# Reordering the attention stage of a fused two-block kernel: what fills TensorE between the heads

**Profiler page.** One profiled execution on the slowest core, in us unless ns is written; L12 is line 12 of the kernel. 1 busy time (PEld: TensorE's weight loads), 2 busy tenths in 40 slices (PEclk: granted clock), 3 DMA queues, 4 the chain that ended last, 5 costly groups with the idle time before them and its releaser, 6 DMA issues.

```text
span 2116.3 us, 43501 instructions
## 1 busy us (share of the span) xinstructions
PE 1947.1 (92%) x18926; PEld 1505.0 (71%) x18926; DVE 1265.0 (60%) x1871; ACT 881.6 (42%) x1297; POOL 69.3 (3%) x102
## 2 busy tenths in 40 slices
PE   5999799999999999689999999999887599999997
PEld 2677566766776676478888888887765378888885
DVE  5662177777777777554555545455656667777532
ACT  3242245545546455343322222345336555444321
POOL 2000000000000000000000000000001000000000
PEclk8999999999999999889999999999999799999998
DMA  3224310111111100043222332332110032232331
GB/s 116 78 80 134 104 51 29 40 44 40 34 39 40 44 29 20 2 167 104 100 93 97 100 100 91 99 97 73 60 35 26 5 104 92 99 100 96 92 94 68
DMA packets 50443, 154.12 MB, mean 73 GB/s; under 512 B 8400, under 2 KB 10704, under 8 KB 49744
## 3 DMA queue, kind: packets, MB, share of 16 engines
q1 hardware_dynamic: 50112, 149.26, 21.7%
q10 hardware_dynamic: 144, 2.10, 0.3%
HBM read 145.04 MB, written 6.29 MB: 72 GB/s over the span
## 4 chain that ended last, share of the span: by engine, by line
PE 50%; DVE 4%; ACT 2%; issue 1%; DMA 0%; POOL 0%; POOLq 0%; ACTq 0%; DVEq 0%
PE bank L1397 15%; PE bank L1398 14%; PE bank L1396 14%; PE bank L1484 1%; PE bank L1485 1%; PE bank L1486 1%; PE bank L1521 0%; ACT w_hi L1603 0%; DVE room L2114 0%; DVE room L2081 0%; PE bank L1504 0%; PE bank L1565 0%; PE bank L1556 0%; PE bank L1467 0%; DVE w_lo L148 0%
## 5 line engine op out<-in xcount | busy, mean ns | idle before, releaser
L1603 ACT ACTIVATE w_hi<-raw 128x1024 fp32r<-128x1024 f32 (+2 forms) x200 | 202.9, 1016 | 515.1 <-PE bank L1398 467.6
L1396 PE MATMUL bank<-h_hi,w_hi 128*128 128x512 f32 x896 | 349.9, 391 | 0.1
L1397 PE MATMUL bank<-h_lo,w_hi 128*128 128x512 f32 x896 | 348.6, 389 | 0.0
L1398 PE MATMUL bank<-h_hi,w_lo 128*128 128x512 f32 x896 | 348.6, 389 | 0.0
L148 DVE TENSOR_TENSOR w_lo<-raw,w_hi 128x1024 fp32r<-128x1024 f32 (+2 forms) x200 | 234.3, 1173 | 166.8 <-ACT w_hi L1603 166.3
L1397 PEld LDWEIGHTS bank<-h_lo,w_hi 128*128 128x128 f32 x896 | 168.2, 188 | 35.7 <-issue 0.7
L1396 PEld LDWEIGHTS bank<-h_hi,w_hi 128*128 128x128 f32 x896 | 168.2, 188 | 35.7 <-issue 0.7
L1398 PEld LDWEIGHTS bank<-h_hi,w_lo 128*128 128x128 f32 x896 | 168.2, 188 | 35.0
L141 PE MATMUL bank<-xg_hi,g_hi 128*128 128x512 f32 x256 | 103.5, 404 | 25.3 <-DVE xg_lo L148 17.1
L1396 PE MATMUL bank<-y_hi,w_hi 128*128 128x512 f32 x256 | 101.0, 395 | 12.9 <-DVE y_lo L148 12.9
L670 ACT ACTIVATE swapT<-invT 64x256 f32<-64x256 f32 x160 | 66.4, 415 | 105.7 <-DVE invT L1128 57.5
(11 more groups left out here) (359 smaller groups left out, 4089.4 us busy)
## 6 DMA issues: line engine op xcount, KB each, us to landing
raw<-in_w_conv SPq DMA_DIRECT2D x64, 512.0 KB, 3.2
raw<-in_w_up SPq DMA_DIRECT2D x44, 512.0 KB, 3.3
raw<-in_w_out SPq DMA_DIRECT2D x32, 512.0 KB, 3.8
raw<-in_w_in SPq DMA_DIRECT2D x20, 512.0 KB, 3.3
g_raw<-in_w_g SPq DMA_DIRECT2D x16, 512.0 KB, 3.3
g_raw<-in_w_r SPq DMA_DIRECT2D x16, 512.0 KB, 3.8
w_k<-in_w_k SPq DMA_DIRECT2D x16, 512.0 KB, 3.3
w_v<-in_w_v SPq DMA_DIRECT2D x16, 512.0 KB, 3.5
```

Of the source, the lines that this page charges most:

```text
L1396: pe.matmul(to, whi, hi, start=begin, stop=False)
L1397: pe.matmul(to, whi, lo, start=False, stop=False)
L1398: last = pe.matmul(to, wlo, hi, start=False, stop=end)
L1603: act.activation(w_hi[:, g % RING, 0:width], raw[:, g % RAW, 0:width], ACT.Copy).then_inc(S("whi"), 1)
```

**Old kernel.**

| what | us |
|---|---|
| median of the timed runs | 2124.29 |
| the profiled execution, its own time | 2118.11 |
| its span | 2116.3 |
| PE busy in the span | 1947.1 (92%) |
| DVE busy in the span | 1265.0 (60%) |
| ACT busy in the span | 881.6 (42%) |

**Task.**

```python
def second_block(x, ...):
    h = rmsnorm(x, norm1_g)
    xa, ya, sq, sk, sv, dq, dk, dv = split(h @ w_in)
    out_a = rg_lru(causal_dwconv(xa), ...) * gelu(ya)      # a linear recurrence over tokens
    out_b = stick_breaking(sq, sk, sv)                     # 4 heads, causal
    out_c = diff_attention(dq, dk, dv, ...)                # 4 heads, two softmaxes each
    x = x + concatenate([out_a, out_b, out_c]) @ w_out
    ...                                                    # norm, gated feed-forward, norm

def stick_breaking(q, k, v):       # for each block of 128 queries
    z = q @ k.T * scale
    log_1m = where(earlier, log_sigmoid(-z), 0)
    tail = reverse_cumsum(log_1m) - log_1m
    return where(earlier, exp(log_sigmoid(z) + tail), 0) @ v

def diff_attention(q, k, v, lam):  # for each block of 128 queries
    p = softmax(q1 @ k1.T * scale + bias) - lam * softmax(q2 @ k2.T * scale + bias)
    return rmsnorm(p @ v, g_sub) * (1 - lam_init)

def rg_lru(xa, ...):
    r, i = sigmoid(xa @ w_r + b_r), sigmoid(xa @ w_i + b_i)
    log_a = -8 * r * softplus(-lam)
    a = exp(log_a);  u = sqrt(-expm1(2 * log_a)) * (i * xa)
    return scan(h = a * h + u)
```

**Change tried.** The in stage makes six groups instead of four, the first two being the inputs of recurrence 0 (`x` 0 and `y` 0). The items are put in another order and the steps are spread anew: the recurrence's last part is done in the third head (n = 2), and the output projection's first half runs from the end of the third head over all places of the fourth. In each head the stick-breaking tail sums go ahead of the differential scores. The reciprocals of the four blocks are made in one instruction. ScalarE is told to load the table set that holds both the logarithm and the exponential, ahead of the waits of the norm factors, of the recurrence's last part and of each head's stick-breaking.

```diff
-    HEAD = [8, 10, 12, 14]
-    ITEMS = [("x", 0), ("y", 0), ("v", 0), ("w", 0), ("v", 1), ("w", 1),
-             ("x", 1), ("g", 0), ("y", 1), ("q", 9), ("q", 11), ("q", 13), ("g", 1), ("q", 15),
-             ("x", 2), ("y", 2), ("x", 3), ("g", 2), ("y", 3), ("g", 3)]
+    HEAD = [("x", 0), ("y", 0), ("q", 8), ("q", 10), ("q", 12), ("q", 14)]
+    ITEMS = [("v", 0), ("g", 0), ("w", 0), ("v", 1), ("w", 1), ("x", 1), ("y", 1),
+             ("q", 9), ("g", 1), ("q", 11), ("x", 2), ("y", 2), ("q", 13), ("x", 3),
+             ("g", 2), ("q", 15), ("y", 3), ("g", 3)]
     ITEMS += [("o", n) for n in range(DC)]
-    LRU_AT = {1: [(0, 0)], 7: [(0, 1)], 8: [(0, 2)], 9: [(0, 3)], 10: [(1, 0)], 12: [(1, 1)], 13: [(1, 2)], 14: [(1, 3)],
-              15: [(2, 0)], 17: [(2, 1)], 18: [(2, 2)], 19: [(3, 1)]}
-    LRU_ALONE = {(2, 6): [(2, 3), (3, 0)], (3, 0): [(3, 2)], (3, 1): [(3, 3)]}
+    LRU_AT = {1: [(0, 1)], 2: [(0, 2)], 3: [(0, 3)], 6: [(1, 0)], 8: [(1, 1)], 9: [(1, 2)], 10: [(1, 3)], 11: [(2, 0)],
+              14: [(2, 1)], 15: [(2, 2)], 16: [(3, 0)], 17: [(3, 1)]}
+    LRU_ALONE = {(2, 1): [(2, 3)], (2, 5): [(3, 2)], (2, 6): [(3, 3)]}
-    STEPS = [(5, 3, 4, 4, 8, 5, 4, 15, 0, 0), (6, 4, 5, 5, 9, 6, 6, 6, 5, 0), (6, 3, 4, 5, 8, 8, 0, 0, 2, 0),
-             (0, 0, 0, 0, 4, 4, 4, 4, 4, 12)]
+    STEPS = [(12, 4, 3, 3, 4, 5, 4, 5, 10, 0), (8, 5, 5, 5, 5, 6, 5, 5, 6, 0), (10, 4, 4, 0, 2, 0, 0, 0, 4, 0),
+             (3, 2, 2, 3, 3, 3, 3, 3, 2, 4)]
 ...
             def in_stage():                                   # TensorE
-                for k in range(4):
-                    unit(AT["in2"] + k, bank[k][:, :], of(h), range(DC), True, True, "h2_lo" if k == 0 else None)
+                for k in range(len(HEAD)):
+                    need(pe, S("copied"), k - 3)
+                    unit(AT["in2"] + k, bank[k % 4][:, :], of(h), range(DC), True, True, "h2_lo" if k == 0 else None)
 ...
                 for n in range(4):                            # TensorE, attention
                     fill(n, 0)
+                    pe.wait_ge(S("spm"), 2 * n + 2)
+                    ...                                       # the tail sums, moved up
+                    t.then_inc(S("tail_mm"), 1)
+                    fill(n, 1)
                     for b in range(TB):
                         ...                                   # scores of the differential head
                         t.then_inc(S("d_mm"), 1)
-                        fill(n, 1 + b)
-                    pe.wait_ge(S("spm"), 2 * n + 2)
-                    ...                                       # the tail sums
-                    fill(n, 5)
+                        fill(n, 2 + b)
 ...
             def factor(tag, name, to):                        # ScalarE
+                act.preload_act_table_set(LOG_EXP)
 ...
                 else:                                         # lru, part 3
+                    act.preload_act_table_set(LOG_EXP)
                     act.wait_ge(S("one_minus"), n + 1)
 ...
-                if (n, s_) == (3, 2):
+                if (n, s_) == (2, 7):
                     for k in range(4):
                         whole(k)
 ...
                 def size(n):
                     act.wait_ge(S("z_mm"), n + 1)
                     need(act, S("logw"), n)
+                    act.preload_act_table_set(LOG_EXP)
                     act.activation(za, zs, ACT.Abs).then_inc(S("zabs"), 1)
 ...                                                           # Exp and Ln of za now follow in size()
             def inputs(kind, n, from_):                       # VectorE, taken out of behind()
                 dve.tensor_tensor(xy[:, 2 * (kind == "y") + n % 2, :], from_[:, :], rs[:, 1, :], ALU.mult)\
                     .then_inc(S("copied"), 1)
 ...
             def attention():                                  # VectorE
                 for n in range(4):
+                    dve.wait_ge(S("sb_ln"), n + 1)
+                    ...                                       # sp_, ex and the mask, moved up from block 0
+                    diagonal(sp_, "spm")
                     behind(n, 0)
+                    dve.wait_ge(S("tail_mm"), n + 1)
+                    dve.tensor_tensor(ex, ex, zs, ALU.add).then_inc(S("sum"), 1)
+                    behind(n, 1)
                     for b in range(TB):
                         ...                                   # differential scores and their maxima
+                        if b == 3:
+                            dve.wait_ge(S("w"), n + 1)
+                            diagonal(ex, "wm")
+                        behind(n, 2 + b)
+                    dve.wait_ge(S("dexp"), 8 * n + 8)
+                    dve.reciprocal(ds_[:, 3, :, :], ds_[:, 1, :, :]).then_inc(S("drec"), 1)
```

More of the change, by code:

```diff
@@ L1221, in dense_phase @@
     LRUCH = 4
+    LOG_EXP = "natural_log_exp_and_others"
     GELU = float(np.sqrt(2.0 / np.pi))
@@ L1260, in dense_phase @@
                "x": lambda n: [n], "y": lambda n: [4 + n], "o": lambda n: []}
-    stage("in2", [ins["w_in2"][k] for k in HEAD])
+    stage("in2", [ins["w_in2"][columns[kind](n)[0]] for kind, n in HEAD])
     stage("items", [w for kind, n in ITEMS for w in ([ins["w_out3"][n, :, 0:4 * P]] if kind == "o" else
@@ L1434, in in_stage @@
             def in_stage():
-                for k in range(4):
-                    unit(AT["in2"] + k, bank[k][:, :], of(h), range(DC), True, True, "h2_lo" if k == 0 else None)
+                for k in range(len(HEAD)):
+                    need(pe, S("copied"), k - 3)
+                    unit(AT["in2"] + k, bank[k % 4][:, :], of(h), range(DC), True, True, "h2_lo" if k == 0 else None)
                     if k == 0:
                         totals("out2")
-                pe.wait_ge(S("copied"), 4)
+                pe.wait_ge(S("copied"), len(HEAD))
             def between():
@@ L1500, in scores @@
                     hp = rows[n % 2]
-                    pe.wait_ge(S("copied"), 4 if n < 2 else evacuated(ITEMS.index(("q", 11))))
+                    pe.wait_ge(S("copied"), len(HEAD) if n < 2 else evacuated(ITEMS.index(("q", 11))))
                     need(pe, S("sum"), n)
@@ L1511, in attention @@
                     fill(n, 0)
+                    pe.wait_ge(S("spm"), 2 * n + 2)
+                    for i in range(TB - 1, -1, -1):
+                        at = ZAT[i]
+                        t = pe.matmul(zs[:, at:at + N(i)], C["minus_after"], sp_[:, at:at + N(i)], start=True,
+                                      stop=(i == TB - 1), skip_group_check=True)
+                        for j in range(i + 1, TB):
+                            t = pe.matmul(zs[:, at + (j - i) * P:at + N(i)], C["minus_all"],
+                                          sp_[:, ZAT[j]:ZAT[j] + N(j)], start=False, stop=(j == TB - 1),
+                                          skip_group_check=True)
+                    t.then_inc(S("tail_mm"), 1)
+                    fill(n, 1)
                     if n == 2:
@@ L1666, in lru @@
                 if part == 0:
-                    act.wait_ge(S("copied"), evacuated(ITEMS.index(("y", n))))
+                    act.wait_ge(S("copied"), evacuated(ITEMS.index(("y", n))) if n else 2)
                     need(act, S("ix"), n)
@@ L1693, in in_stage @@
             def in_stage():
-                for k in range(4):
+                for k in range(len(HEAD)):
                     split(AT["in2"] + k + RING)
+                    if k == 2:
+                        lru(0, 0)
                     if k == 0:
@@ L1720, in behind @@
                     lru(n_, part)
-                if (n, s_) == (3, 2):
+                if (n, s_) == (2, 7):
                     for k in range(4):
                         whole(k)
-                if (n, s_) == (3, 5):
+                if (n, s_) == (3, 1):
                     act.wait_ge(S("sb_out"), 2)
@@ L1735, in size @@
                     need(act, S("logw"), n)
+                    act.preload_act_table_set(LOG_EXP)
                     act.activation(za, zs, ACT.Abs).then_inc(S("zabs"), 1)
-                size(0)
-                for n in range(4):
-                    hp, op = rows[n % 2], rows[1 - n % 2]
                     act.wait_ge(S("zabs"), n + 1)
@@ L1744, in attention @@
                     act.activation(za, za, ACT.Ln, bias=one[:, 0:1]).then_inc(S("sb_ln"), 1)
+                size(0)
+                for n in range(4):
+                    hp, op = rows[n % 2], rows[1 - n % 2]
                     behind(n, 0)
+                    act.wait_ge(S("sum"), n + 1)
+                    act.activation(ex, ex, ACT.Exp).then_inc(S("w"), 1)
+                    behind(n, 1)
                     for b in range(TB):
@@ L2002, in channels, with inputs @@
                                          op0=ALU.mult, op1=ALU.mult).then_inc(S("copied"), 1)
+            def inputs(kind, n, from_):
```

(40 more changed lines are left out.)

**Outcome.** Change in run time: +1.3%.

The changed kernel takes 2151.11 us (median of four runs, 2149.57 to 2153.37) against 2122.28 us before (four runs, 2119.84 to 2130.24). The ratio is 1.0129 with a 95% interval of 1.0104 to 1.0153: it is slower by 1.0 to 1.5%. The profiled execution took 2149.57 us, its span is 2147.8 us. PE is busy 1960.8 us (91%), DVE 1264.2 us (59%), ACT 867.6 us (40%).

What follows compares the result with a forecast made beforehand. TensorE, busy 92%, was taken to set the end; gains were to come from its idle time and low clock around the heads. 25 - 14 + 8 = 19 us gave 2105 us, 8 times in 10 between 2084 and 2122.

Steps and rivals of the forecast that it cites:

- the tail sums come off the end of the chain: End of each head: the tail sums leave the chain, one reason given for about 8 us less idle time.
- the other 33 us of idle time: TensorE's idle time from 1420 to 1750 us outside the fourth head's 21.4 us hole; to shrink by about 8 us.
- The fourth head's hole: 1650 to 1680 us, TensorE idle 21.4 us; output steps should all but close it, about 25 us back with the clock.
- 28 output steps of three matmuls of about 0.41 us, 34 us of work: Fourth head: the output projection work said to fill TensorE's empty places there.
- The third head's new hole: Third head, places 3 to 7 with two steps: 14 us of new idle time on TensorE.
- The clock: Fourth head's hole, granted clock 0.50 to 0.57: its 8.6 us of matmuls would take about 4 us less at full clock.
- The table loads: Each head: one 1.28 us table load leaves the chain, counted within the 8 us of shrinking idle time.
- The way to the other side that was named: Third head's hole as long as the old one, TensorE's bank waits some 3 us a head: near 2136 us; slower 0.11.

**Why the prediction was wrong.**

**What happened.** The change made the kernel slower by 1.3% because it put the tail sums of the stick-breaking head ahead of the differential scores. They had been what TensorE did, together with 8 to 16 steps of the other matmuls (a step is one of the pieces into which the projections that fill the gaps are cut), while VectorE and ScalarE turned the last scores into weighted probabilities. That chain took 11 to 18 us before and 9 to 17 us after; after the change only 0 to 6 steps stand beside it, and TensorE's wait ahead of the transposes of the probabilities rose from 12.8 to 40.2 us. With the old order alone put back on all three engines, the changed kernel took 2132.59 instead of 2151.11 us and that wait was 19.2 us; with the new order alone put into the kernel before, it went from 2123.76 to 2159.36 us. With twelve of the changed kernel's steps moved to between the last scores and the transposes (and VectorE's other work there behind the probabilities, which alone gave 2149.15 us) it took 2139.09 us. The old order brings three engines' work back at once, so the reciprocals of the softmaxes, made in one instruction behind the last exponential, move with it; that instruction waits 0.9 us for the exponential in the first head and not at all in the others, and isn't the cause.

**The step that failed: "the tail sums come off the end of the chain", and the other 33 us of idle time "should shrink by about 8".** The prediction took the tail sums for a link in the chain that ends a head. They were a link: without them, and with what else moved in it, the chain became 8.6 us shorter over all four heads. But they were its cover too: TensorE had work there while the other engines did theirs, and the idle time grew instead of shrinking. The prediction had no loss at all in the first two heads; they became 17.7 and 11.4 us longer, as much as the whole measured loss (28.8 us). TensorE's wait for the evacuation of the differential scores did fall, but by less (30.6 to 16.8 us).

**The fourth head's hole: right in direction, too large.** The prediction let output steps fill 21.4 us of idle time in the fourth head, and with the clock let 25 us come back. The hole closed as one stretch, but the fourth head became shorter by 10.0 us. With the old order put back it was 16.0 us shorter than before, so some 6 us of what is missing are the order's. The step that was mis-sized is "28 output steps of three matmuls of about 0.41 us, 34 us of work". 0.41 us is the recorded length of one matmul, and these lengths overlap: where TensorE does nothing else, at a granted clock of 1.00, matmuls of this size start 0.23 us apart. From the kernel before, 38 of them without a gap:

```profile
1449.78 0.39 PE L1397 MATMUL bank<-h_lo,w_hi 128*128 128x512 f32 x1
1450.01 0.39 PE L1398 MATMUL bank<-h_hi,w_lo 128*128 128x512 f32 x1
...
1458.17 0.39 PE L1398 MATMUL bank<-h_hi,w_lo 128*128 128x512 f32 x1
```

A step of three is then 0.68 us, and the 28 steps are 19 us, estimated from that stretch. TensorE had little more than half the filling there that the sum gave it. The Trainium skill (page "Perfetto Trace Analysis", section "Tensor Engine Instruction (MATMUL, LD_WEIGHTS)") says that the end of a matmul in a trace is estimated from its size and not observed; the trace fits that, with records of 0.39 us that start 0.23 us apart.

**The third head's new hole: about right.** Forecast were 14 us of new idle time in the third head. It became 3.9 us longer with 14 steps fewer, which are 9.5 us by the same rate: 13 us together. Its idle time rose by 12.5 us, and still by 10 us with the old order put back.

**The clock: the wrong sign.** Forecast were 4 us back at full clock from the fourth head. There it rose from 0.78 to 0.85, but it is 0.82 to 0.86 in every head, where the other three had 0.91 to 1.00. PE is busy 205.75 us in the heads against 203.39 us, with 16 steps less, which are 10.9 us by the same rate: by this estimate the matmuls that stayed took 13 us longer, beside 20.6 us more idle time (53.0 to 73.6 us). So the two column groups that now go ahead of the heads start them 10.1 us later and gave no busy time back in them.

**The table loads: a term that could not come.** One 1.28 us load a head was to leave the chain. But in each head's stick-breaking the change puts the load behind ScalarE's wait for the scores, so it only moved from ahead of the logarithm to ahead of the absolute value, and from the end of that wait to the end of the logarithm the first head takes 5.2 us in both kernels. What went are loads elsewhere: 13 from 1440 us to the end of the fourth head, where there were 24. With the loads of the change alone, the kernel before kept its time: the ratio is 1.0006 (0.9988 to 1.0025). The Trainium skill (page "ScalarE: Activation LUTs", section "Table sets: the hidden batching unit") says that one set holds both the logarithm and the exponential; the trace agrees: in the first head the stick-breaking's exponential and logarithm now run behind one load of 1.28 us, where the kernel before has a load between the two.

**The way to the other side that was named** was the third head's hole, and some 3 us a head in which VectorE evacuates the items late, 2136 us. Only the end was like it: the waits came ahead of the transposes, 6 to 13 us a head, and those at the items' banks were 4.9 us in all.

**What stays open.** With the old order and nearly the old steps in the first two heads the changed kernel still took 2129.20 us, some 7 us over the kernel before (ratio 1.0034, 1.0019 to 1.0048). Where it lies is seen with the old order alone put back: there PE's idle time in the heads is as before the change (53.3 us against 53.0), and PE is busy 205.55 us against 203.39 us with 16 steps less, at a granted clock of 0.82 to 0.93. What is left is matmuls that take longer, and not a wait. The six units, the items' order and the third head's empty places were not tried apart, so what lowers the clock stays open.

**What to carry to other kernels.**

Before matmuls are moved to an earlier place, ask what the other engines do while they run: work that looks like a link at the end of a stage may be the cover of a chain beside it, and then something of the same length has to take its place. A schedule of steps fits one order of the chains; when the order changes, count anew, at each wait, the time that the waited-for chain needs and the TensorE time that stands beside it. Take the time of a step from how far apart matmuls start in a fully busy stretch, and not from the mean length of one record. Before a load counts as ahead of a wait, look in the code or the trace on which side of the wait it stands.

**What was not expected of the hardware.**

In the changed kernel the granted clock was 0.66 in a stretch of 10 us in which PE was busy 10.00 us, right behind a wait of only 0.9 us; the kernel before had 1.00 through the same wait and the scores behind it. The kind of matmul that follows doesn't explain it. In the changed kernel the clock was 0.64 already in the 1.40 us of small matmuls ahead of its first 256-column ones; and when the kernel before had only its tail sums put first, the clock was 0.68 right behind the same wait and the same scores, in the same 15 matmuls of 512 columns that ran at 1.00 in the kernel before. Each is one profiled execution, and why the clock fell in one and not in the other stays open. The rows, busy time by stretch of the changed kernel (two), of the kernel before with the tail sums first, and of the kernel before:

```profile
1470.00:1480.00 10.00, 10.00 (x51) 9.29 (x50) 3.77 (x3) 6.43 (x5) 0.00 (x0) 0.66 0.18 54
1471.84:1473.24 1.40, 1.40 (x9) 1.40 (x9) 0.00 (x0) 1.25 (x1) 0.00 (x0) 0.64 0.79 205
1464.64:1470.00 5.36, 5.28 (x17) 3.85 (x16) 0.86 (x1) 5.28 (x5) 0.00 (x0) 0.68 0.17 70
1462.67:1466.29 3.62, 3.62 (x18) 2.71 (x17) 0.00 (x0) 3.56 (x4) 0.00 (x0) 1.00 0.28 111
```
